# The last six down-projection items as twelve halves with at most three in flight

## What was changed

The last six down items are sent as twelve halves of 512 KB (128 partitions x 1024 float32) from their own tensor `de`, in the slots they had before. Half `h` gets one of three semaphores, `h % 3`, and from the fourth half on SyncE waits, before it issues half `h`, until half `h - 3` has landed. For the first five of these items a half is one chunk of 128 hidden units by all 1024 outputs; the last item keeps its split by outputs. TensorE waits for each half instead of each item. Each half lies in one piece in HBM.

```diff
@@ -57,6 +57,7 @@
 USED_AT = (KD, 2 * KD, 2 * KD + KD * 4 * FSTEP[2] // SLOT_W)
 N_GU, N_DN = USED_AT[2], N_HID // 2
 N_F = N_GU + N_DN
+N_ENDS = 12
 
 
 C_C, C_BSC, C_BSH, C_GM, C_GAIN, C_PE = 0, 8, 16, 24, 32, 38
@@ -76,7 +77,7 @@
     return bass.AP(ap.tensor, ap.offset + off, [list(ap.ap[0])] + dims)
 
 
-def layer(nc, xT, cols, shc, oneh, rel, off, gain, ada_e, ada_p, wkv1, wkv2, wq, w1, wo, gu0, gu1, dn, dl,
+def layer(nc, xT, cols, shc, oneh, rel, off, gain, ada_e, ada_p, wkv1, wkv2, wq, w1, wo, gu0, gu1, dn, de,
           wgl, w2, out):
 
 
@@ -221,7 +222,7 @@
         s_m = [sem(f"main{i}_in") for i in range(4)]
         s_ex = {k: [sem(f"ring{k}{i}_in") for i in range(n)] for k, n in (("e", 2), ("z", 4), ("c", 2), ("m", 3), ("n", 3), ("a", 2))}
         s_nin, s_half, s_bias = sem("near_in"), sem("near_halves"), sem("bias_done")
-        s_out, s_last = sem("out_done"), sem("last_in")
+        s_out, s_end = sem("out_done"), [sem(f"end{i}_in") for i in range(3)]
         s_eps, s_init, s_silc, s_pre, s_gvd, s_bvp, s_bvs, s_sq, s_sqd, s_ssp, s_xstd, s_xrec, s_rsp, s_rsb = map(
             sem, "eps_set pool_init silc_done pre_done gv_done bv_x_psum bv_sbuf xsq xsq_added xss_psum xstd xrec xrs_psum xrs"
             .split())
@@ -284,6 +285,10 @@
             if kind == "w":
                 return s_m[i], 16 * (5 + n)
             return s_ex[kind][i], 16 * n
+
+        def end_sem(h):
+
+            return s_end[h % 3], 16 * (h // 3 + 1)
 
         def f_src(f):
             return gu0[f] if f < 2 * KD else gu1[f - 2 * KD] if f < N_GU else dn[f - N_GU]
@@ -414,11 +419,15 @@
                 elif kind == "n":
 
                     sp.wait_ge(*((s_pvB, 1), (s_L, 12), (s_S, 12))[i])
-                if f < N_F - 1:
+                if f < N_F - N_ENDS // 2:
                     sp.dma_start(f_slot(f), f_src(f)).then_inc(f_sem(f)[0], 16)
                 else:
-                    for i, s_ in enumerate((f_sem(f)[0], s_last)):
-                        sp.dma_start(f_slot(f)[:, D * i:D * i + D], dl[i]).then_inc(s_, 16)
+                    for i in range(2):
+                        h = N_ENDS + 2 * (f - N_F) + i
+                        if h >= 3:
+
+                            sp.wait_ge(*end_sem(h - 3))
+                        sp.dma_start(f_slot(f)[:, D * i:D * i + D], de[h]).then_inc(end_sem(h)[0], 16)
 
             for f in range(N_F):
                 ffn(f)
@@ -1422,7 +1431,9 @@
 
             for i in range(N_HID - 2):
                 f = N_GU + i // 2
-                if i % 2 == 0:
+                if i >= N_HID - N_ENDS:
+                    pe.wait_ge(*end_sem(i - N_HID + N_ENDS))
+                elif i % 2 == 0:
                     pe.wait_ge(*f_sem(f))
                 if i % 8 == 0:
                     pe.wait_ge(s_aTe, i // 8 + 1)
@@ -1434,7 +1445,7 @@
                     mm.then_inc(s_fu, 1)
 
             for b in range(2):
-                pe.wait_ge(*((s_last, 16) if b else f_sem(N_F - 1)))
+                pe.wait_ge(*end_sem(N_ENDS - 2 + b))
                 down(N_HID - 2, b, D * b)
                 down(N_HID - 1, b, D * b + HALF).then_inc(s_y, 1)
 
@@ -1504,8 +1515,10 @@
     dn = dn.transpose(0, 2, 1, 3)
 
     last = dn[-1:].reshape(1, P, 2, 2, 2, 256).transpose(0, 1, 4, 2, 3, 5)
-    dl = last.reshape(P, 2, D).transpose(1, 0, 2)
-    dn = dn[:-1].reshape(N_DN - 1, P, SLOT_W)
+    last = last.reshape(P, 2, D).transpose(1, 0, 2)
+    n = N_DN - N_ENDS // 2
+    de = np.concatenate([dn[n:-1].transpose(0, 2, 1, 3).reshape(N_ENDS - 2, P, D), last])
+    dn = dn[:n].reshape(n, P, SLOT_W)
 
     ada = rows(a["w_ada"][0], 6 * D).reshape(P, KD, 6, D)
     sc_sh = np.stack([ada[:, :, 1], ada[:, :, 0]], 2).reshape(P, KD, 2, KD, P)
@@ -1535,7 +1548,7 @@
 
     shared = {k: np.ascontiguousarray(v) for k, v in dict(
         oneh=buckets_by_distance(), rel=rel, off=off, gain=gain, ada_e=ada_e, ada_p=ada_p, wkv1=wkv1, wkv2=wkv2, wq=wq, w1=w1, wo=wo, gu0=gu0, gu1=gu1,
-        dn=dn, dl=dl, wgl=wgl, w2=w2).items()}
+        dn=dn, de=de, wgl=wgl, w2=w2).items()}
     maps = []
     for core in range(NCORES):
         shc, valid = shape_constants(core)
```

## The computation

```python
for l in range(DEPTH):
    mod = jax.nn.silu(c) @ w_ada[l] + b_ada[l]
    sh_m, sc_m, gt_m, sh_f, sc_f, gt_f = jnp.split(mod, ADA_CHUNKS, axis=-1)
    h = rmsnorm(x, g_mix[l]) * (1.0 + sc_m[:, None]) + sh_m[:, None]
    proj = h @ w_in[l]
    ...
    x = x + gt_m[:, None] * (mix @ w_out[l])
    h = rmsnorm(x, g_ffn[l]) * (1.0 + sc_f[:, None]) + sh_f[:, None]
    gate, up = jnp.split(h @ w_gu[l], 2, axis=-1)
    x = x + gt_f[:, None] * ((jax.nn.silu(gate) * up) @ w_down[l])   # w_down: 2816 x 1024
```

## The kernel as it stood

| quantity | value |
| --- | --- |
| median of 3 runs | 263.46 us |
| the profiled execution's own time | 260.9 us |
| its span, first to last instruction (slowest core) | 258.8 us |
| spans of the eight cores | 256.7 to 258.8 us |
| TensorE (PE) busy | 224.5 us, 87% |
| VectorE (DVE) busy | 124.8 us, 48% |
| HBM read | 82.79 MB, 321 GB/s over the span |
| DMA packets | 13716, 83.35 MB |
| chain that ended last, by engine | PE 61%, DMA 24%, DVE 5%, ACT 3% |
| of it, loads `main<-dn_dram` | 13% |

### One profiled run, no edit

How to read it: one execution, slowest core, us unless ns; L and a number is a source line. 1 busy time by engine, 2 the same in 40 slices (tenths; PEclk the granted TensorE clock), 3 DMA queues, 4 the chain that set the end, 5 groups by cost and what they waited for, 6 DMA issues and landing times.

```text
span 258.8 us, 3509 instructions; the slowest of 8 cores (256.7 to 258.8 us)
## 1 busy us (share of the span) xinstructions
PE 224.5 (87%) x1380; PEld 133.9 (52%) x1380; DVE 124.8 (48%) x224; ACT 90.5 (35%) x181; POOL 25.8 (10%) x42
## 2 busy tenths in 40 slices
PE   3287939999989999989999877799999999997674
PEld 0066617777855468846578454244333334584342
DVE  0636626776736675757456598740596101010002
ACT  5614122223583218695531864644130000000000
POOL 3013000000320460520000000000000000000000
PEclk9999989999999999999999999889999999999999
DMA  7999999999999989999999999999999999999981
GB/s 167 321 319 318 356 315 359 340 326 336 349 307 320 346 303 335 329 337 322 328 318 343 323 343 339 346 341 349 338 341 351 339 334 333 356 313 337 333 318 53
DMA packets 13716, 83.35 MB, mean 322 GB/s; under 512 B 1933, under 2 KB 2606, under 8 KB 4996
## 3 DMA queue, kind: packets, MB, share of 16 engines
q1 hardware_dynamic: 10536, 65.42, 75.1%
q0 software_dynamic: 2624, 17.30, 20.3%
q10 hardware_dynamic: 540, 0.40, 0.6%
HBM read 82.79 MB, written 0.33 MB: 321 GB/s over the span
## 4 chain that ended last, share of the span: by engine, by line
PE 61%; DMA 24%; DVE 5%; ACT 3%; issue 3%; SPq 2%; DVEq 0%
PE ps L1093 23%; DMA main<-dn_dram 13%; DMA main<-ada_e_dram 11%; PE ps L1395 11%; PE ps L1114 3%; PE ps L1104 3%; PE ps L1263 3%; PE ps L1316 3%; PE ps L1169 2%; PE ps L1048 2%; PE ps L1180 2%; PE ps L1201 2%; PE ps L1212 1%; PE ps L1418 1%; DVE L L948 1%
## 5 line engine op out<-in xcount | busy, mean ns | idle before, releaser
L1093 PE MATMUL ps<-whi,hhi 128*128 128x512 f32 x96 | 40.3, 420 | 1.2 <-ACT VB L643 1.2
L1093 PE MATMUL ps<-whi,hlo 128*128 128x512 f32 x96 | 37.9, 394 | 0.0
L1093 PE MATMUL ps<-wlo,hhi 128*128 128x512 f32 x96 | 37.7, 393 | 0.0
L525 ACT ACTIVATE whi<-wraw 128x512 fp32r<-128x512 f32 (+1 forms) x20 | 14.1, 711 | 36.2 <-PE ps L1093 27.4
L1093 PEld LDWEIGHTS ps<-whi,hhi 128*128 128x128 f32 x96 | 18.3, 190 | 12.3 <-issue 6.5
L784 DVE TENSOR_TENSOR wlo<-wraw,whi 128x512 fp32r<-128x512 f32 (+1 forms) x20 | 16.4, 820 | 16.4 <-ACT whi L525 16.4
L1093 PEld LDWEIGHTS ps<-whi,hlo 128*128 128x128 f32 x96 | 18.2, 189 | 4.2
L1093 PEld LDWEIGHTS ps<-wlo,hhi 128*128 128x128 f32 x96 | 18.3, 190 | 3.2
L802 DVE SCALAR_TENSOR_TENSOR acc_l<-ring_a,silc,acc_l 128x1024 f32<-128x1024 f32 x12 | 17.4, 1450 | 0.5
L1026 DVE TENSOR_TENSOR actn<-ps,sil 128x512 f32<-128x512 f32 (+1 forms) x3 | 1.9, 646 | 29.3 <-ACT sil L730 29.3
L802 DVE SCALAR_TENSOR_TENSOR acc_l<-ringe,silc,acc_l 128x1024 f32<-128x1024 f32 x12 | 15.4, 1281 | 0.7 <-DMA ringe<-ada_p_dram 0.2
(11 more groups left out here) (207 smaller groups left out, 377.4 us busy)
## 6 DMA issues: line engine op xcount, KB each, us to landing
main<-ada_e_dram SPq DMA_DIRECT2D x8, 1024.0 KB, 20.2
ring_a<-ada_p_dram POOLq DMA_DIRECT2D x8, 1024.0 KB, 12.1
ringe<-ada_p_dram POOLq DMA_DIRECT2D x6, 1024.0 KB, 12.1
ringz<-gu_dram SPq DMA_DIRECT2D x6, 1024.0 KB, 20.8
main<-wq_dram SPq DMA_DIRECT2D x4, 1024.0 KB, 18.7
main<-w_dram SPq DMA_DIRECT2D x4, 1024.0 KB, 10.6
main<-wo_dram SPq DMA_DIRECT2D x4, 1024.0 KB, 10.7
main<-gu_dram SPq DMA_DIRECT2D x4, 1024.0 KB, 16.9
```

Of the source, the lines that this page charges most:

```text
L525: nc.scalar.activation(split(0, w), raw_slot(w), ACT.Copy).then_inc(s_whi, 1)
L1093: mm = MM(bank[:, :], H[h][:, kk, P * t:P * t + P], split(p, w)[:, c0:c0 + 512], start=(kk == 0 and i == 0), stop=(kk == KD - 1 and i == 2))
```

## Expected

The prediction took loading to bound the stretch, with DMA engines busy up to 251 us. It took 1.0 us for an evener stream end off 263.5 us, charging bubbles nothing: 262.5 us, range 260.3 to 266.3 us (8 in 10).

## Timing with the edit

Slower: a run takes 1.2% more time than it did.

| | before | after |
| --- | --- | --- |
| median (lowest to highest), us | 262.82 (260.94 to 263.52), 4 runs | 264.94 (264.08 to 266.62), 4 runs |
| ratio to before | | 1.0119, 95% interval 1.0077 to 1.0162 |
| profiled execution, span of the slowest core | 258.8 us | 262.0 us |
| spans of the eight cores | 256.7 to 258.8 us | 260.1 to 262.0 us |
| DMA packets | 13716, 83.35 MB | 14436, 83.35 MB |

The change made the kernel slower by 1.2%, and all eight cores show it: the shortest span after is longer than the longest before. Some executions of a kernel run in a slower state of the chip, and every ratio leaves these out. The ratio is also not the plain quotient of the two medians: those differ by 2.1 us (0.8%), while the ratio stands for 3.1 us, with an interval of 2.0 to 4.3 us. The two profiled executions differ by 3.2 us in their spans.

A forecast was written before the change was run, and what follows sets the result against it.

The forecast's parts named there:

- two queued halves are 3.1 us of work, against 2.0 us to hide, so bubbles cost nothing: At each gated issue: 1024 KB still queued outlasts a small transfer's issue to landing, 1.1 us in hand; charged nothing.
- The gain of about 1 us from an even end of the stream: End of the load stream: a three-half limit speeds lagging engines, last half lands earlier; about 1 us, at most 1.9.
- The strongest way to a loss that the forecast named: Nine gated issues: interleaved halves leave engines dry some 0.5 us each; less the 1 us gain, about 267 us.
- The stretch is bound by loading: Where the change acts: DMA engines busy up to 251 us; TensorE waits 0.7 to 1.7 us for the next item.
- Bytes, packets and the finer waits of TensorE: Last six down items: no bytes added or removed; finer waits save TensorE nothing beyond its slack.

## Looking back

### Why the prediction was wrong

The change sends the last six down items as twelve halves of 512 KB and lets SyncE issue a half only when the half three places in front has landed. It took 264.94 us against 262.82 us (medians), and the ratio is 1.0119 (1.0077 to 1.0162). Forecast were 262.5 us, 1 us less than the 263.46 us that the kernel before had then. The stated range of 260.3 to 266.3 us holds the measured time only because it left room for a loss: the direction was wrong, and slower by over 1% had been given a chance of 0.22.

**The main cause.** The waits let the DMA engines run dry. From 232 to 248 us the cores moved 1.05 MB less on average than before, which is 3.1 us at their rate of 334 GB/s; the ratio is 3.1 us too, and in the profiled executions the last half landed 3.2 us later (257.37 us against 254.15). With the same halves and no wait the kernel took 261.59 us against 262.17 us of the kernel before beside it, a ratio of 0.9978: the loss was gone. With the wait put six places in front it was gone too (0.9986); at four places 1.0067, at two places 1.0328.

**The step that failed: two queued halves are 3.1 us of work, against 2.0 us to hide, so bubbles cost nothing.** The forecast set the two halves that are still queued when one lands against the time that a small store took from issue to landing, and charged 0 us. This took the 16 engines for one. A half has landed when the last engine has its part, and by then the others are far ahead. On the slowest core the busy share began to fall at 235.3 us, while the first of the twelve halves landed at 237.5 and the last engine finished the third, the last one then queued, near 240.1. From 237.5 to 239.0 us about one engine worked, at 27 GB/s in place of 340. New data moved 0.9 to 1.6 us after that issue (core 4: issue at 237.25, stream back from 238.1; core 5: 237.51 and 239.15). The stock for the engines in front was not 3.1 us but nothing. The term was put at 0 us and measured 3.1 us.

The profile of before held the warning, and the prediction had read it: the stream ran out over 2.75 us, with 110 and 18 GB/s. It was booked only as a gain to be had, not as a spread that a short queue must cover. And the slowest core was not the one with the widest spread. On core 1 of the kernel before the stream fell from 249.5 us on, and its last half was in only at 253.98 us, 4.5 us later. The first two lines are its DMA view, 248 to 258 us in 40 slices of 0.25 us, the last is the row of the weight loads that waited for that half:

```profile
DMA  7989996432111010000000000000000000793880
GB/s 311 393 295 328 344 328 262 197 115 98 33 49 66 33 66 16 33 33 16 33 16 33 0 0 0 0 0 0 0 0 0 0 0 29 176 275 94 197 250 29
...
253.98 0.68 PEld L1418 LDWEIGHTS ps<-main,actT 128*64 128x64 f32 x8 [0.18 <-DMA main<-dl_dram]
```

The Trainium skill says in "DMA: Bandwidth & Descriptors", section "Why a DMA increments its semaphore by 16 and not by 1", that a DMA runs on up to 16 engines that finish independently. By that rule a wait for a landing is a wait for the slowest of them; the trace agrees: around the landing at 237.5 us the stream was down to 27 GB/s, about one engine.

**The gain of about 1 us from an even end of the stream.** Nothing of it can be measured. With the wait six places in front the end still trailed off over 80, 45 and 18 GB/s, and the time can't be told from that without waits. There was also less to gain than the 1.9 us that the forecast took as its bound, from a last half at 252.3 us in place of 254.2. On the slowest core of the kernel before, TensorE was busy with the loads in front of the last half from 251.60 us on, and waited only 0.19 us for it; an earlier last half alone is worth that 0.19 us. For more, the load in front would have to come earlier too, for which TensorE had waited 0.66 us. Whether a tight limit evens out the end can't be told from these runs, since its gaps cost more.

**The strongest way to a loss that the forecast named** was the right mechanism in outline (halves largely through when one lands, engines dry), but it spread the cost over nine equal gaps of 0.5 us, to 267 us. The runs put most of it in the first passage: with only the first three of the nine waits kept, the ratio was still 1.0096 (1.0067 to 1.0125), a loss of 2.7 us of stream where the whole change lost 3.1. The deep queue lets the engines drift apart unseen, and the first waits expose all of that drift at once. This last sentence fits the trace; that the spread grows with the depth of the queue was not tried.

**What stood.** The stretch is bound by loading; the chain of waits of the changed kernel hangs on gated loads from 240 us to the last burst. Bytes, packets and the finer waits of TensorE moved nothing, as forecast: all of them are in the run without SyncE's wait.

Open is why one engine falls behind by several us on one core and less on another (from 236 to 240 us the cores of the change moved 134 to 278 GB/s), and what the six later waits cost by themselves.

### What to carry to other kernels

In a kernel bound by its loads, a wait of the issuing queue for an earlier landing must leave enough queued to cover the spread between the 16 engines and the start of a new transfer together. By the slowest core of the change that is an estimated 4.8 us plus 1.6 us; 2560 KB, 7.7 us of stream at 340 GB/s, were enough, and 1536 KB (4.6 us) and less were not; five places, 2048 KB, were not tried. Read that spread from the DMA view: how long the stream takes to trail off at its end is the first hint, and it has to be read on every core. A load whose slot is free long ahead is best issued at once; a finer piece is free as long as the queue stays deep.

### What the runs showed of the hardware

- From issue to landing a half took 4.2 to 6.6 us with three in flight (chain of waits and issues on the slowest core), where the stream's rate alone gives 1.5 us for 512 KB. An even share of three in flight would be 4.6 us. The Trainium skill puts the first-byte latency of the SyncE path at about 0.6 us ("DMA: Bandwidth & Descriptors", section "Specifications"); after the first gated issue these traces show 0.9 to 1.6 us from issue to the first rise of the stream, and the measurement decides here.
- TensorE's granted clock fell after the holes. On the slowest core of the change it waited 2.68 us before 245.50 us, and from 248 to 252 us the windows view gives 0.67, a mean between full speed (2.4 GHz) and the lower level (1.2 GHz); 16 matmuls then took 3.29 us in place of 1.95. It cost nothing, since TensorE still waited 0.63 us for the next half. The rows: us, busy time and count of PE, PEld, DVE, ACT, POOL, then PEclk, DMA share, GB/s.

```profile
240.00:244.00 4.00, 2.17 (x16) 0.97 (x16) 0.00 (x0) 0.00 (x0) 0.00 (x0) 1.00 0.83 251
244.00:248.00 4.00, 2.32 (x16) 1.07 (x16) 0.00 (x0) 0.00 (x0) 0.00 (x0) 0.90 0.82 246
248.00:252.00 4.00, 3.13 (x18) 1.30 (x16) 0.00 (x0) 0.00 (x0) 0.00 (x0) 0.67 0.97 325
```

- In the run with halves and no wait, the slowest core had a mean granted clock of 0.81 in every stretch from 232 to 254 us, so 32 matmuls took 4.43 us in place of 3.67. That execution took 260.95 us, the fastest of the ten: with the loads as the bound, the slower TensorE did not show.
